# The join after 32 experts: rows of 30 experts added during the last two, the last two joined by products

## The diff under test

- An expert's output is evicted by VectorE, times `gate_f`, in place of a copy on ScalarE (`GF2` is `GF` in the layout of the 64-row experts).
- Expert 30 is no longer scattered; only experts 0 to 29 go through `y_d`, and the load back waits for these. VectorE adds the loaded rows, times their gates, straight to `X` for token blocks 0 to 2; for block 3 ScalarE scales and GpSimd adds.
- TensorE's join has products with two one-hot matrices (`HOTB` for expert 30, `HOT` for 31) and no diagonal ones. `joined` adds the PSUM straight to `X`.
- `FGa` is loaded before the last 8 pieces of weights; the `gv` weights are loaded behind the rows. The last 8 pieces use ten places, not six. The low part of only the first `gv` piece is split ahead, at the end of the join on VectorE. The first two `gv` pieces take split places 0 and 1.
- One filler group, not two, before the last expert's turn and its second product. `more_*` adds to `X` by products, and TensorE's join stands in both branches of a test for such blocks.

```diff
-        W.raw_places = [4, 6, 10, 11, 14, 15]
+        W.raw_places, W.raw_kept = [0, 1, 2, 3, 4, 6, 10, 11, 14, 15], dict(W.raw_last)
         pieces_in(*used[-8:])
...
-        def out_act(e, n):
+        def out_vec(e, n):
...
-                e.activation(YB[z][:, hh * 512:(hh + 1) * 512], R.bank(f"ey{n}", hh)[:, :], ACT.Copy).then_inc(*R.free(f"ey{n}", hh))
+                e.tensor_tensor(YB[z][:, hs], R.bank(f"ey{n}", hh)[:, :], GF[:, hs] if big(n) else GF2[:, :], ALU.mult).then_inc(
+                    *R.free(f"ey{n}", hh))
...
             for n in range(NE):
                 silu(n)
-                if n > 0:
-                    out_act(e, n - 1)
-            out_act(e, NE - 1)
+            scale_rows_act(e)
             W.high(e, AHEAD)
+        def add_rows_vec(e, *tbs):
+
+            for k in range(2):
+                for tb in tbs:
+                    if k == 0:
+                        e.wait_ge(S(f"y_in{tb}"), 32)
+                    else:
+                        e.wait_ge(*rows_added(tb, 0))
+                    stt(e, X[:, tb, :], Y2[tb][k], small[:, 32 + 4 * k + tb:33 + 4 * k + tb], X[:, tb, :], ALU.mult, ALU.add).then_inc(
+                        rows_added(tb, k)[0], 1)
+
+        def scale_rows_act(e):
+
+            e.wait_ge(S("y_in3"), 32)
+            for k in range(2):
+                e.activation(Y2[3][k], Y2[3][k], ACT.Copy, scale=small[:, 35 + 4 * k:36 + 4 * k]).then_inc(S("early0"), 1)
+
+        def add_rows_pool(e, own):
+
+            e.wait_ge(S("early0"), 32 + 2)
+            e.tensor_tensor(Y2[3][0], Y2[3][0], Y2[3][1], ALU.add).then_inc(*own.up())
+            e.wait_ge(*own.now())
+            e.tensor_tensor(X[:, 3, :], X[:, 3, :], Y2[3][0], ALU.add).then_inc(S("early1"), 1)
...
             half_gated(NE - 1)
-            W.low(e, AHEAD)
+            add_rows_vec(e, 0)
+            out_vec(e, NE - 1)
+            add_rows_vec(e, 1)
...
         def join_pe(e):
-            e.wait_ge(S("weights"), 2 * TB + 1)
+            e.wait_ge(S("weights"), 2)
+            e.wait_ge(*R.done(f"ey{NE - 2}"))
             for tb in range(TB):
                 bs = [R.claim(e, "jn", 2 * tb + h) for h in range(2)]
-                e.wait_ge(S(f"y_in{tb}"), 32)
                 for h in range(2):
-                    for k in range(2):
-                        mm(e, bs[h][:, :], DG[:, k, tb, :], Y2[tb][k][:, h * 512:(h + 1) * 512], k == 0, False)
+                    rows = slice(HALF * h, HALF * (h + 1))
+                    mm(e, bs[h][:, :], HOTB[rows, tb * P:(tb + 1) * P], YB[0][rows, 0:512], True, False)
                 if tb == 0:
                     e.wait_ge(*R.done(f"ey{NE - 1}"))
...
-                e.tensor_tensor(XN[:, tb, hs], R.bank("jn", 2 * tb + h)[:, :], GF[:, hs], ALU.mult).then_inc(*R.free("jn", 2 * tb + h))
-
-            e.wait_ge(*R.done("ada5", 1))
+                e.tensor_tensor(X[:, tb, hs], X[:, tb, hs], R.bank("jn", 2 * tb + h)[:, :], ALU.add).then_inc(*R.free("jn", 2 * tb + h))
+
+            e.wait_ge(S("xa"), 4)
             for tb in range(TB - 1):
+                if tb == 2:
+                    add_rows_vec(e, 2)
+                    e.wait_ge(*rows_added(2, 1))
                 joined(tb, 0)
                 joined(tb, 1)
                 e.wait_ge(*R.done("jn", 2 * tb + 1))
-                e.tensor_tensor(X[:, tb, :], X[:, tb, :], XN[:, tb, :], ALU.add).then_inc(S("xa"), 1)
-                e.wait_ge(S("xa"), tb + 1)
                 if tb == 0:
                     e.wait_ge(S("final_in"), 16)
                 e.tensor_tensor(XN[:, tb, :], X[:, tb, :], FGa[:, :], ALU.mult).then_inc(S("xn"), 1)
...
+            W.low(e, W.index["gv"][1])
...
             e.wait_ge(*R.full("ada5", 1))
-            W.load(e, more_at + 2)
+            W.load(e, more_at - 8)
+            e.wait_ge(S("weights"), 2)
+            e.dma_start(FGa[:, :], g["final_g"].partition_broadcast(P)).then_inc(S("final_in"), 16)
+            W.load(e, more_at)
             e.wait_ge(*R.full(f"x{NE - 1}"))
-            e.wait_ge(S("y_out0"), 16 * (NE // 2))
+            e.wait_ge(S("y_out0"), 16 * (NE // 2 - 1))
             e.wait_ge(S("y_out1"), 16 * (NE // 2 - 1))
-            pairs_sync(e, lambda tb: S(f"y_in{tb}"))
-            e.dma_start(FGa[:, :], g["final_g"].partition_broadcast(P)).then_inc(S("final_in"), 16)
+            pairs_sync(e, 0, 1)
+            for place in (7, 5):
+                e.wait_ge(*W.freed(W.raw_kept[place]))
+            pairs_sync(e, 2, 3)
             W.load(e, more_at + 4)
```

More of the change, by code:

```diff
@@ L493, in program @@
         LASTG = sb("LASTG", [P, 4])
-        LASTI = sb("LASTI", [P, 4], I32)
         RB = sb("RB", [P, 36])
@@ L500, in program @@
         ORD = sb("ORD", [P, 1], I32)
-        LT = sb("LT", [P, 1], I32)
+        LT = sb("LT", [P, 2], I32)
         for i in range(3):
@@ L595, in program @@
         DF = sb("DF", [P, NE])
+        GI = [sb(f"GI{i}", [P, NBLK], I32) for i in range(4)]
+        GIF = [sb(f"GIF{i}", [P, NBLK]) for i in range(2)]
         pop()
@@ L600, in program @@
         SOo = sb("SOo", [P, DE])
-        GO = sb("GO", [P, TB, P])
-        YO = sb("YO", [P, D])
+        YO = same("YO", "raw6", [P, D])
+        GO = same("GO", "raw6", [P, TB, P], skip=4096)
         pop()
@@ L610, in program @@
         FGa = sb("FGa", [P, D])
-        DG = sb("DG", [P, 2, TB, P])
+        HOTB = sb("HOTB", [P, T])
+        GF2 = sb("GF2", [P, 512])
         Y2 = [[XN[:, 2 * tb + k, :] for k in range(2)] for tb in range(2)]
@@ L650, in program @@
         HOTI = same("HOTI", "FGa", [P, T], I32)
+        MOREI = same("MOREI", "XN", [P, T], I32, skip=4096)
+        MOREH, MOREG = XN[:, 2, 0:T], XN[:, 3, 0:2]
         gate_d = nc.dram_tensor("gate_d", [2 * T, 1], F32, kind="Internal").ap()
@@ L671, in program @@
                 n_item("wo", g["w_out"][0], k, 4, h)
-        W.split_more = len(W.w)
+        W.split_more = len(W.w) + 2
         def big(n):
@@ L889, in program @@
             if n > 0:
-                pieces_plan("ed", n - 1, f"ey{n - 1}", 2 if big(n - 1) else 1, A_)
+                pieces_plan("ed", n - 1, f"ey{n - 1}", 2 if big(n - 1) else 1, V_)
             if n + 1 < NE:
@@ L1907, in first_vec @@
             e.memset(ZR[:, :], 0.0).then_inc(S("c_vec"), 1)
-            e.memset(LASTG[:, 0:1], 0.0).then_inc(S("c_vec"), 1)
+            e.memset(LASTG[:, 0:2], 0.0).then_inc(S("c_vec"), 1)
             e.wait_ge(*R.done("vc"))
@@ L2464, in experts_pool @@
                 e.dma_start(DD[h:h + HALF, :], DST[0:HALF, 0:NE]).then_inc(S("twice"), 16)
-                e.dma_start(LT[h:h + HALF, :], TOK[0:HALF, NE - 1:NE]).then_inc(S("twice"), 16)
+                e.dma_start(LT[h:h + HALF, :], TOK[0:HALF, NE - 2:NE]).then_inc(S("twice"), 16)
             for n in range(NE):
@@ L2468, in experts_pool @@
                     fetch(e, n + 4)
-                if n < NE - 1:
+                if n < NE - 2:
                     spread(e, n)
-                if n == 8:
-                    gates_pool(e)
                 if n == 12:
                     last_rows_pool(e, own)
+            add_rows_pool(e, own)
         WSN = [z[:, :].rearrange("p (g s) -> p g s", g=4) for z in tmpT]
@@ L2484, in gating_loads_act @@
                 e.dma_start(WSN[q], g["a_w_sp_2"][0, 4 * q:4 * q + 4].rearrange("g t s -> t g s")).then_inc(S(f"wsn{q}"), 16)
-        def gates_pool(e):
-            for k in range(2):
-                for tb in range(TB):
-                    e.tensor_scalar(DG[:, k, tb, :], ident[:, :], small[:, 32 + 4 * k + tb:33 + 4 * k + tb], None, ALU.mult).then_inc(
-                        S("weights"), 1)
         def gating_pool(e):
@@ L2501, in last_rows_pool @@
             e.wait_ge(S("gates"), 4)
-            e.indirect_dma_start(out=LASTG[:, 0:1], out_offset=None, in_=gate_d,
-                                 in_offset=bass.IndirectOffsetOnAxis(ap=LASTI[:, 2:3], axis=0),
-                                 bounds_check=2 * T - 1, oob_is_err=False).then_inc(S("gates_in"), 16)
+            for i, at in enumerate((NE - 2, NE - 1)):
+                e.indirect_dma_start(out=LASTG[:, i:i + 1], out_offset=None, in_=gate_d,
+                                     in_offset=bass.IndirectOffsetOnAxis(ap=GI[3][:, at:at + 1], axis=0),
+                                     bounds_check=2 * T - 1, oob_is_err=False).then_inc(S("gates_in"), 16)
             e.iota(HOTI[:, :], pattern=[[1, T]], base=0, channel_multiplier=0).then_inc(*own.up())
             e.wait_ge(S("twice"), 64)
-            e.tensor_copy(LASTG[:, 1:2], LT[:, :]).then_inc(*own.up())
+            e.tensor_copy(LASTG[:, 2:4], LT[:, :]).then_inc(*own.up())
             e.wait_ge(*own.now())
             e.tensor_copy(HOT[:, :], HOTI[:, :]).then_inc(*own.up())
+            e.tensor_copy(HOTB[:, :], HOTI[:, :]).then_inc(*own.up())
             e.wait_ge(*own.now())
-            e.wait_ge(S("gates_in"), 16)
```

(116 more changed lines are left out.)

## The computation

```python
# end of first_block: each row goes to two of 32 experts, weighted by its two gates
x = x + gate_f * hierarchical_moe(h, ...)     # gate_f: one vector of 1024
x = rms_norm(x, final_g)
...
# start of second_block
x = x + gmlp_mixer(rms_norm_2(x, a_norm), a_w_in, ...)   # first product: h @ a_w_in
```

## Where the time went without the edit

| | |
|---|---|
| median of 3 runs | 1898.28 us |
| the profiled execution's time / its span | 1900.93 / 1899.2 us |
| PE (TensorE) busy | 1805.5 us (95%) |
| DVE (VectorE) / ACT (ScalarE) / POOL (GpSimd) busy | 985.5 / 768.9 / 265.7 us |
| chain that ended last: PE / DMA / DVE / ACT | 61% / 18% / 9% / 5% |
| DMA rate in the slices of the experts | about 410 GB/s |
| L421 `wlo<-raw,whi` (DVE), mean of one | 1199 ns |

### Profiler output for the unedited kernel

One profiled execution on the slowest core, in us unless ns is written; L12 is line 12 of the kernel. 1 busy time (PEld: TensorE's weight loads), 2 busy tenths in 40 slices (PEclk: granted clock), 3 DMA queues, 4 the chain that ended last, 5 costly groups with the idle time before them and its releaser, 6 DMA issues.

```text
span 1899.2 us, 25781 instructions
## 1 busy us (share of the span) xinstructions
PE 1805.5 (95%) x10215; PEld 1357.2 (71%) x10215; DVE 985.5 (52%) x1439; ACT 768.9 (40%) x1282; POOL 265.7 (14%) x345
## 2 busy tenths in 40 slices
PE   5999989999999999899989999999999999999997
PEld 4768845544544444388779899897777779899796
DVE  6776641111111111544466867777445467866868
ACT  4434200000000000343355666565555546655665
POOL 4110121121211110300001110111111111011111
PEclk9999989999999999999999999999999999999999
DMA  8456499999999999732337786765212136677673
GB/s 306 159 200 207 149 381 357 413 415 413 411 411 413 416 409 364 279 111 82 85 70 175 167 199 152 193 150 180 67 46 89 45 89 162 161 188 190 167 174 110
DMA packets 160774, 415.57 MB, mean 219 GB/s; under 512 B 11813, under 2 KB 92626, under 8 KB 135050
## 3 DMA queue, kind: packets, MB, share of 16 engines
q1 hardware_dynamic: 123952, 343.73, 48.1%
q0 software_dynamic: 28128, 59.50, 16.3%
q10 hardware_dynamic: 8570, 10.64, 1.7%
HBM read 375.01 MB, written 18.62 MB: 207 GB/s over the span
## 4 chain that ended last, share of the span: by engine, by line
PE 61%; DMA 18%; DVE 9%; ACT 5%; issue 5%; POOL 1%; SPq 1%; POOLq 0%; DVEq 0%; ACTq 0%
PE ps L476 58%; DMA raw<-in_ffn_w_gu 4%; DMA raw<-sums 4%; DMA raw<-in_w_expert_up 3%; DVE wlo L421 2%; ACT whi L391 2%; DMA raw<-in_ffn_w_down 2%; DMA raw_whi<-in_w_expert_up 2%; DMA raw_wlo<-in_w_expert_down 1%; DMA early<-in_ada_w 1%; DVE sums L305 1%; ACT raw L274 1%; DVE X L3324 1%; PE ps L2560 1%; PE ps L2610 1%
## 5 line engine op out<-in xcount | busy, mean ns | idle before, releaser
L421 DVE TENSOR_TENSOR wlo<-raw,whi 128x1024 fp32r<-128x1024 f32 (+1 forms) x254 | 297.4, 1199 | 103.9 <-ACT whi L391 102.3
L391 ACT ACTIVATE whi<-raw 128x1024 fp32r<-128x1024 f32 (+1 forms) x254 | 254.5, 1033 | 214.2 <-PE ps L476 101.9
L2675 DVE COPY XS<-ps 128x512 f32<-128x512 f32 x24 | 16.6, 692 | 243.8 <-PE ps L2560 234.5
L476 PE MATMUL ps<-whi,ATh 128*128 128x512 f32 x308 | 120.9, 392 | 6.8 <-DVE X L3324 6.8
L476 PE MATMUL ps<-wlo,ATh 128*128 128x512 f32 x308 | 120.0, 390 | 0.0
L476 PE MATMUL ps<-whi,ATl 128*128 128x512 f32 x308 | 119.9, 389 | 0.0
L2693 ACT ACTIVATE SGs<-ps 128x256 f32<-128x256 f32 x24 | 9.2, 383 | 234.0 <-PE ps L476 234.0
L476 PE MATMUL ps<-hT3h,whi 128*128 128x256 f32 (+1 forms) x352 | 103.2, 293 | 0.6 <-DVE hT3l L473 0.6
L476 PE MATMUL ps<-hT5h,whi 128*128 128x256 f32 (+1 forms) x352 | 103.1, 293 | 0.6 <-DVE hT5l L473 0.6
L476 PE MATMUL ps<-hT3l,whi 128*128 128x256 f32 (+1 forms) x352 | 103.1, 293 | 0.0
L476 PE MATMUL ps<-hT5h,wlo 128*128 128x256 f32 (+1 forms) x352 | 103.0, 293 | 0.0
(11 more groups left out here) (565 smaller groups left out, 4462.6 us busy)
## 6 DMA issues: line engine op xcount, KB each, us to landing
raw<-in_ffn_w_gu SPq DMA_DIRECT2D x44, 1024.0 KB
raw<-in_w_expert_gate SPq DMA_DIRECT2D x34, 1024.0 KB
raw<-in_w_expert_up SPq DMA_DIRECT2D x34, 1024.0 KB
raw<-in_w_expert_down SPq DMA_DIRECT2D x30, 1024.0 KB
raw_whi<-in_w_expert_down SPq DMA_DIRECT2D x18, 1024.0 KB
raw_wlo<-in_w_expert_up SPq DMA_DIRECT2D x16, 1024.0 KB
raw_whi<-in_w_expert_gate SPq DMA_DIRECT2D x16, 1024.0 KB
raw_wlo<-in_w_expert_down SPq DMA_DIRECT2D x16, 1024.0 KB
```

What stands on the lines that cost most here:

```text
L391: e.activation(hi[:, c], x, ACT.Copy).then_inc(self.S("w_hi"), 1)
L421: e.tensor_tensor(lo[:, c], raws[h], hi[:, c].bitcast(F32), ALU.subtract).then_inc(self.S("w_lo"), 1)
L476: return e.matmul(o, l, r, start=start, stop=stop, skip_group_check=True)
L2675: e.tensor_copy(XS[n % 2][:, :, :], R.bank(f"x{n}")[:, :].rearrange("p (c n) -> p c n", c=KC)).then_inc(*R.free(f"x{n}"))
```

## On the chip

The kernel now needs 0.56% less time.

| | before | after |
|---|---|---|
| median | 1897.58 us (6 runs, 1895.68 to 1900.66) | 1889.76 us (6 runs, 1888.08 to 1891.95) |
| ratio after / before | | 0.9944, 95% interval 0.9928 to 0.996 |
| span of the profiled execution | 1899.2 us | 1889.1 us |
| PE / DVE / ACT busy | 1805.5 / 985.5 / 768.9 us | 1790.8 / 1017.4 / 746.6 us |

A forecast was written before the change was run, and what follows sets the result against it. Weights' transfers bound the kernel to about 765 us, then a serial join. Join 10 us shorter, 2 gained by ten places, 2 lost to ScalarE's splits: 1888 us, range 1883 to 1894.

The forecast's parts named there:

- what stands behind the join: TensorE's products after the join: claimed to start sooner by whatever was left of the saving, with no size of their own.
- the join's stretch, forecast 10 us shorter: Last expert's eviction to first product with the next weights: claimed to fall from 33.3 us to some 23.5.
- VectorE's work from the last output's eviction to the joining of block 3: VectorE in the join: eviction, adding rows, joining blocks 0 to 2 and one scaling, claimed to take 14 us.
- 9.2 us behind that: Block 3's first joined half to next product: 9.0 us before, about 1.4 spared by direct addition, about 1.6 added by low split.
- This was forecast, at 2 us: In the join, ScalarE's splits of late-loaded next weights could hold up squares and VectorE's scaling of block 0: 2 us lost.
- the forecast 23.5: Claimed length in us of the stretch from the last expert's eviction to the first product with the next weights.
- the forecast 36 us: A follow-up's forecast: first gv product 35.5 to 36.5 us after the second product of expert 31's up piece starts.
- The ten places for the last weights, counted as 2 us: Before the join: last pieces sent for sooner, at most 3.7 us of slack; gain vector takes over 1, 2 counted.
- The strongest way to the other side: In the join: late rows and weights, VectorE standing, TensorE at lower clock; 12 us lost, about 1900 us; slower 0.05.

## Looking back

### Why the forecast time was right, and most of its sum wrong

**The main cause of the measured gain is the turn of the split places, not the join.** The high and low parts of the weights lie in four split places, taken in turn, and the change deals them from place 0 where they were dealt from place 2. With that one number put back, the changed kernel took 1897.67 us, beside 1899.81 of the kernel before, which is not clear of noise; with that number alone in the kernel before it took 1890.68 us, beside the same 1899.81. The whole change took 1889.76 us, beside 1897.58. In the traces the number is worth 8.7 us: at the start of the first feed-forward stage ScalarE stood 10.34 us before it could write `SX1hi`, an operand of the stage that lies over split place 3, since the stage's second piece of weights had fallen on that place and was in use to 975.15 us. TensorE, waiting for ScalarE, then stood idle for 6.06 us, and its next 27 products ran at the lower clock, which cost about 2.6 us more (an estimate from their spacing of 0.21 us, not 0.12). With the pieces dealt from place 0 the second piece falls on place 1, the wait, the pause and the lower clock are gone, and from the stage's first product to a group of 24 products about 100 us on it takes 99.5 us in place of 108.2.

**The step that failed: what stands behind the join.** The prediction let TensorE's products behind the join start sooner by whatever the join had saved, and gave that stretch no gain of its own; it did not follow the change of the places further than the `gv` pieces. The diff showed the edit; the profile before showed its price in the chain of waits, as 11.8 us in which no product stands in the chain, 170 us behind the stretch that was studied.

**The step that was mis-sized: the join's stretch, forecast 10 us shorter.** From the second product of expert 31's up piece to the first `gv` product it measured 42.80 us before and 40.26 after: 2.5 us, of which 1.7 are the two filler groups in front of the last expert's last steps (1.99 and 1.88 us before, 1.13 and 1.02 after). From the end of the last expert's products on it is 0.8 us (33.4 and 32.6). The steps off the path did go: expert 30's scatter, the load behind it, the diagonal products. The prediction added up VectorE's work from the last output's eviction to the joining of block 3, and put 9.2 us behind that; from block 3's first joined half to the `gv` product it was 9.07 us. The sum of VectorE's work was about right too, but it was laid end to end, and it was not done end to end:

- 2.2 us: TensorE ended the last expert at 771.7 us, but VectorE, in its order, first waited for block 0's rows and added them, and evicted the last output at 773.99.
- 5.1 us: VectorE stood from 777.2 to 782.26 us at the code for more blocks, which is skipped. Without that code the joined half followed at once. The kernel before has such code at this place too, but there VectorE's 4.04 us of idle time ended with TensorE's products, so at most that much can be the skipping.
- 1.3 us: the scaling of block 0 waited for the norm's factor, as the squares had waited behind the splits of late weights. This was forecast, at 2 us.
- 0.85 us: one multiplication of 128x1024 took 2.08 us, not 1.23, while GpSimd added block 3's rows.

Together 9.4 us, against the 9.1 us by which the stretch from the last expert's products to the first `gv` product (32.6 us) exceeded the forecast 23.5. But they do not come back one by one. With the skipped code taken out the first `gv` product came no sooner; with ScalarE's split of the late weights put behind the squares, 0.3 us; with both edits, 1.3 us; with GpSimd's adding of block 3 put behind its first norm steps too, 0.7 us. VectorE's order, ScalarE's (scaling, splits, squares) and GpSimd's (adding block 3, then the norm's small steps) end within about a microsecond of each other where block 0 is scaled (787.0 us for GpSimd's adding, 788.1 for VectorE, 788.3 for the second square), and block 3's rows, which landed 15 us after that up product began, pass through all three. That these chains run side by side is shown; which order would give the forecast 36 us is not.

**The ten places for the last weights, counted as 2 us: not seen.** The DMA share from 740 to 765 us rose from 0.85 to 0.93, but the rows loaded earlier are among what was moved. The second up product of the last expert came at 764.02 us, at 763.70 before, and counted from the turning of that expert's rows (747.66 and 748.72 us) 1.4 us later.

**The strongest way to the other side did happen in part.** The prediction feared that VectorE would stand at block 0 and that TensorE, idle meanwhile, would start the next products at a lower clock. VectorE stood at block 0's rows before the last eviction, and TensorE, idle in the join (11.6 of 26 us busy from 780 to 806, before 23.4), had a granted clock of 0.74 there. The first products of the next stage ran at the full clock all the same. A fall of the clock that cost time, 1.6 us and not 12, came 100 us later: the 192 products of the `go` weights took 45.43 us, 43.83 before. Its tie to the join was not found.

So the total came out by luck, by two errors of about equal size: 7.5 us too much for the join, and 8.7 us for a stage that was not looked at. In the traces the join's 2.5 us and the stage's 8.7, less the 1.6 us at the lower clock, make 9.6 of the 10.1 us between the two traced executions.

### What to carry to other kernels

Where buffers are dealt in turn, an edit that shifts the turn moves every later assignment: follow it to each place where memory is lent to something else, and look there in the chain of waits for a stretch without TensorE. Price such a wait by TensorE's own idle time and by the clock behind it, not by the wait of the engine that was held up: here 10.34 us on ScalarE were 6.06 us of idle TensorE and about 2.6 us at the lower clock. When a serial stretch is split over three engines, sum up each engine's own order, with its waits and its skipped code, and take the longest; a saving on one of them is worth only the distance to the next. If a forecast comes true, check in stretches from a common event that it came true where it was forecast.

### What the runs showed of the hardware

Testing for code that is not run, and passing over it, cost time on the engines that did so. With the further blocks' code taken out, VectorE's 5.1 us were gone, and so were 2.8 us of TensorE's before its first join product. VectorE passes over its code there; TensorE only tests at that place, since its join stands in the branch that is taken. The profile's instruction queues carried 82 and 38 packets, not 84 and 40. The Trainium skill, "Runtime: NRT & Kernel Launch", section "Instruction fetch mechanics", says that a taken branch whose target is outside the loaded instructions waits until they are fetched by DMA. The trace agrees in so far as the time and the packets went with the code; it does not show what VectorE waited for in the 5.1 us, so this reason is not shown for it, nor for TensorE's 2.8 us.

VectorE and GpSimd slowed each other: VectorE's product of two operands in SBUF took 2.08 us, begun at 786.04 while GpSimd's addition ran to 787.03; the same product for the block before took 1.23 us. In the kernel without the skipped code VectorE's product began first, at 778.64, and took 1.22 us; there GpSimd's addition, begun at 778.95, took 3.12 us, not 2.36. The Trainium skill, "SBUF — State Buffer", section "Who interferes with whom", has such an instruction contend with a GpSimd instruction that reads SBUF. The trace agrees: the 0.85 us more is near the 0.99 us of overlap, and the later of the two was the one that took longer.

TensorE's clock fell where its work had not changed. In both kernels TensorE pauses 2.33 us before the `go` products. In the changed kernel their spacing goes from 0.23 to 0.43 us some 0.8 us after they begin, and back at 906.3 us (granted clock 0.89 from 895 to 905 us and 0.94 in the 10 us behind, against 1.00): the lower of the two levels, 1.2 GHz in place of 2.4. All six kernels with the changed join took 45.3 to 45.4 us for these 192 products, both with the old join 43.83. What ties it to the join, 100 us earlier, was not found. The other fall, behind TensorE's 6.06 us pause at 981 us, is in both kernels that keep the old turn of the places (granted clock 0.78 from 987 to 1000 us in the kernel before) and in none of the other kernels traced.
